# Two plain chunks instead of three in each of four FFNs, with the input of the fast chunks prepared beside the first

## The diff under test

PLAIN falls from 3 to 2, so each FFN has two plain chunks and nine fast ones. VectorE normalises all of x and forms the first turns inside the first plain chunk; before, it did this in the second. ScalarE rounds the normalised x right after the two gate tiles of the first chunk. GpSimd forms the low parts of the turns ahead of each of the last three units and behind the last; before, the first one had two units more behind it. The order of the sums of weights beside the down tiles and the order of the hidden halves and PSUM banks follow. The part up to the first turn:

```diff
-PLAIN = 3
+PLAIN = 2
...
-        FAST_BANK = (None, 0, 0, 2, 0)
+        FAST_BANK = (None, 2, 2, 2, 2)
...
-                for stop, k in zip((end - 5, end - 2, end - 1, end) if part else (end - 5, end - 4, end - 1, end), range(4)):
+                for stop, k in zip((end - 3, end - 2, end - 1, end) if part else (end - 5, end - 4, end - 1, end), range(4)):
...
-                    down((chunk - 1) % 2)
+                    down((PLAIN - chunk) % 2)
...
+            def first_gate_tiles():
+
+                gate_tiles(False)
+                for k in range(4):
+                    round_xn(k)
+
...
             def ffn_chunks(next_layer=LAYERS):
 
-                def first_chunk(m):
+                def second_chunk(m):
                     if m == 0:
-                        hidden_hi(0, 1)
-                    round_xn(2 * m)
-                    round_xn(2 * m + 1)
-
-                gate_tiles(True, first_chunk)
+                        hidden_hi(1, 1)
+                    round_turns(m)
+
+                gate_tiles(True, second_chunk)
                 if next_layer < LAYERS:
                     load_layer(next_layer)
                 tick()
-                round_turns(0)
+                round_turns(2)
                 pass_v()
-                second_up(1)
-                tick()
-                hidden_hi(1, 1)
-                pass_v(4)
-                tick()
-                pass_v(4)
-                gate_tiles(True, lambda m: round_turns(1 + m))
                 tick()
                 round_turns(3)
+                hidden_hi(0, 0)
                 pass_v()
-                second_up(0)
...
-            def ffn_chunks(g):
-
-                def first_beside(n):
+            def first_ffn_up(g):
+
+                def beside(n):
                     if n == 0:
-                        normalise_x(g, 2)
-                        normalise_x(g, 3)
+                        normalise_x(g, 0)
                     if n == 1:
+                        for k in range(1, 4):
+                            normalise_x(g, k)
+                    if n == 2:
                         make_turns(0)
 
-                normalise_x(g, 0)
-                normalise_x(g, 1)
-                ffn_up(1, first_beside)
-                dve.drain()
-                add_tiles(ffn_out)
+                ffn_up(1, beside)
+
+            def ffn_chunks():
+
                 make_turns(1)
-
-                def second_beside(n):
-                    if n < 2:
-                        make_turns(2 + n)
-                    if n == 2:
+                ffn_up(0, lambda n: make_turns(2 + n) if n < 2 else None)
+
+                def beside(n):
+                    if n == 0:
                         dve.wait_ge(turns_ready, 4 * c.part.n + 1)
                         sums("gate", 0, 2, 0)
-
-                def third_beside(n):
+                    if n == 2:
+                        sums("gate", 2, 3, 0)
                     if n == 4:
-                        sums("gate", 2, 3, 0)
-                    if n == 5:
                         dve.wait_ge(turns_ready, 4 * c.part.n + 3)
                         sums("gate", 3, 4, 0)
                     if n == 6:
                         sums("up", 0, 1, 0)
 
-                ffn_up(0, second_beside)
-                dve.drain()
-                add_tiles(ffn_out, beside=third_beside)
+                dve.drain()
+                add_tiles(ffn_out, beside=beside)
...
-                ffn_up(0)
+                first_ffn_up("ffn1_g")
                 layer_columns(layer)
-                ffn_chunks("ffn1_g")
+                ffn_chunks()
```

More of the change, by code:

```diff
@@ L2292, in _ @@
                 decay_rates()
-                gate_tiles(False)
+                first_gate_tiles()
                 pass_v()
-                second_up(0)
+                second_up(1)
                 ffn_chunks()
@@ L3450, in _ @@
                 take_rt()
-                ffn_up(0)
-                ffn_chunks("ffn2_g")
+                first_ffn_up("ffn2_g")
+                ffn_chunks()
                 if layer + 1 < LAYERS:
```

## The computation

```python
D_FF_2 = 2816

def swiglu(x, w_gate, w_up, w_down):
    return (jax.nn.silu(x @ w_gate) * (x @ w_up)) @ w_down

def second_block(x, ...):
    for l in range(DEPTH_2):   # 2
        x = x + 0.5 * swiglu(rms_norm_2(x, ffn1_norm[l]), ffn1_w_gate[l], ffn1_w_up[l], ffn1_w_down[l])
        ...
        x = x + 0.5 * swiglu(rms_norm_2(x, ffn2_norm[l]), ffn2_w_gate[l], ffn2_w_up[l], ffn2_w_down[l])
    return x
```

## The kernel as it stood

| | |
|---|---|
| time, median of 3 runs (lowest to highest) | 3311.72 us (3311.39 to 3312.14) |
| span of the profiled execution | 3309.8 us |
| PE busy | 3294.3 us, 100% |
| DVE / ACT / POOL busy | 69% / 46% / 66% |
| chain that ended last | PE 87%, DVE 5%, DVEq 4%, issue 1% |
| POOL low part of a weight unit formed in arena, 128x512 | 514 instructions, 1533 ns each |
| granted TensorE clock | full in all 40 slices |

### Its profile

The page is one execution under the profiler, slowest core; times in us unless marked ns, Lnnn a source line. Parts: engine busy times, 40 slices in busy tenths (PEclk is TensorE's granted clock), DMA queues, the critical chain, the costliest instruction groups (busy, mean ns, idle before and its releaser), DMA issues.

```text
span 3309.8 us, 54409 instructions
## 1 busy us (share of the span) xinstructions
PE 3294.3 (100%) x18310; PEld 2817.0 (85%) x18310; DVE 2267.4 (69%) x3503; ACT 1533.1 (46%) x2141; POOL 2194.1 (66%) x2139
## 2 busy tenths in 40 slices
PE   9999999999999999999999999999999999999999
PEld 5888778899889997888888999889987888888998
DVE  8887685888877778714435887777878334247877
ACT  4365664434443336735634333533347445534333
POOL 6443445877778886553356988688875543468886
PEclk9999999999999999999999999999999999999999
DMA  5221453322232223332223322233223222223232
GB/s 224 89 71 64 166 183 111 123 101 98 86 110 96 101 91 105 98 121 69 73 89 105 115 101 101 81 110 114 94 84 114 90 102 71 83 96 108 102 111 98
DMA packets 94488, 343.40 MB, mean 104 GB/s; under 512 B 10609, under 2 KB 11249, under 8 KB 93954
## 3 DMA queue, kind: packets, MB, share of 16 engines
q1 hardware_dynamic: 86978, 312.11, 26.8%
q10 hardware_dynamic: 7360, 29.29, 2.7%
HBM read 335.03 MB, written 2.13 MB: 102 GB/s over the span
## 4 chain that ended last, share of the span: by engine, by line
PE 87%; DVE 5%; DVEq 4%; issue 1%; ACT 1%; DMA 1%; ACTq 0%; SPq 0%
PE ps L685 26%; PE ps L687 26%; PE ps L686 26%; DVEq L2561 2%; PE ps L852 1%; PE ps L853 1%; PE ps L854 1%; PE ps L1387 1%; PE ps L1369 1%; PE ps L934 1%; DMA arena<-in_mod_w 1%; DVE arena L2761 1%; PE ps L1378 1%; DVEq L2783 0%; PE ps L793 0%
## 5 line engine op out<-in xcount | busy, mean ns | idle before, releaser
L631 POOL TENSOR_TENSOR w_lo<-raw,w_hi 128x256 fp32r<-128x256 f32 (+1 forms) x1468 | 1306.3, 921 | 907.9 <-ACT w_hi L1475 905.5
L685 PE MATMUL ps<-a_hi,w_lo 128*128 128x512 f32 (+1 forms) x2728 | 1021.0, 374 | 0.8 <-DVE a_lo L2424 0.3
L687 PE MATMUL ps<-a_hi,w_hi 128*128 128x512 f32 (+1 forms) x2728 | 1006.8, 369 | 0.0
L686 PE MATMUL ps<-a_lo,w_hi 128*128 128x512 f32 (+1 forms) x2728 | 1006.7, 369 | 0.0
L631 POOL TENSOR_TENSOR w_lo<-arena,w_hi 128x512 fp32r<-128x512 f32 x514 | 775.1, 1533 | 180.0 <-ACT w_hi L2074 119.8
L685 PEld LDWEIGHTS ps<-a_hi,w_lo 128*128 128x128 f32 x2728 | 514.1, 188 | 100.5 <-issue 17.1
L687 PEld LDWEIGHTS ps<-a_hi,w_hi 128*128 128x128 f32 x2728 | 514.1, 188 | 87.8
L686 PEld LDWEIGHTS ps<-a_lo,w_hi 128*128 128x128 f32 x2728 | 514.6, 189 | 80.8 <-issue 0.5
L1475 ACT ACTIVATE w_hi<-raw 128x1024 fp32r<-128x1024 f32 x321 | 336.6, 1053 | 323.9 <-PE ps L687 304.8
L685 PE MATMUL ps<-b_hi,w_lo 128*128 128x512 f32 (+1 forms) x1052 | 390.0, 371 | 0.6 <-POOL w_lo L631 0.2
L2074 ACT ACTIVATE w_hi<-arena 128x1024 fp32r<-128x1024 f32 x192 | 203.7, 1061 | 402.3 <-PE ps L687 402.3
(11 more groups left out here) (365 smaller groups left out, 4977.3 us busy)
## 6 DMA issues: line engine op xcount, KB each, us to landing
raw<-in_stream SPq DMA_DIRECT2D x419, 512.0 KB, 3.2
arena<-in_stream SPq DMA_DIRECT2D x148, 512.0 KB, 3.4
arena<-in_mod_w ACTq DMA_DIRECT2D x32, 512.0 KB, 3.9
arena<-in_mod_w SPq DMA_DIRECT2D x16, 512.0 KB, 11.5
arena<-arena ACTq DMA_DIRECT2D x16, 256.0 KB, 3.7
arena<-cum_rows ACTq DMA_DIRECT2D x2, 2048.0 KB, 9.8
xres<-in_x_t SPq DMA_DIRECT2D x4, 512.0 KB, 5.3
arena<-in_first SPq DMA_DIRECT2D x8, 256.0 KB, 11.8
```

Source lines behind the costliest of these rows:

```text
L631: last = pool.tensor_tensor(to[:, at], of[:, at], hi[:, at].bitcast(F32), ALU.subtract)
L685: pe.matmul(out, lo, x_hi, start=start, stop=False)
L686: pe.matmul(out, hi, x_lo, start=False, stop=False)
L687: return pe.matmul(out, hi, x_hi, start=False, stop=stop)
```

## A guess before measuring

The prediction took TensorE to set the end, with 87% of the span in the chain of waits. From 3311.7 us it took 7.6 us for four swaps and added 39 us of waits: 3343 us, range 3314 to 3364 us.

## Measured

Run time went up by 1.0%.

| | before | after |
|---|---|---|
| time, median of 4 runs each (lowest to highest) | 3311.80 us (3311.39 to 3312.14) | 3345.74 us (3345.31 to 3346.36) |
| span of the profiled execution | 3309.8 us | 3344.0 us |
| PE / DVE / POOL busy | 100% / 69% / 66% | 99% / 69% / 66% |

The ratio after to before is 1.0103, with a 95% interval of 1.0091 to 1.0114: the changed kernel is 34 us slower.

What follows compares the result with a forecast made beforehand.

Steps and rivals of the forecast that it cites:

- The swap: In each of four FFNs, a plain chunk (32.6 us on TensorE) becomes a fast one (30.7 us), taking away 1.9 us.
- The first gate tile of the second chunk: Scaled on VectorE behind eight normalisations and two rounds of sums, some 11 us late, starving TensorE by 3 to 6 us.
- Eight normalisations and four rounds of turn sums: VectorE's work after the inverse root, at 0.68 us and about 5.5 us each, 27 us beside two chunks' tiles.
- the late unit: Next weight unit, rounded by ScalarE only after the second chunk's first gate tile; GpSimd's low part then needs 3.7 us.
- 6 to 14 us of waiting in each FFN: TensorE's predicted wait in each of the four FFNs, 39 us in all at the likeliest.
- GpSimd's row: Four low parts of turns and three of units, 7.4 us a pair against TensorE's 5.4 us a unit, leaving no lead.
- the late scaling: VectorE scales the second chunk's first gate tile some 11 us late, delaying ScalarE's rounding of the next weight unit.
- The way to the other side: VectorE and GpSimd run uncontended and units rounded ahead cover the delay, leaving only the 7.6 us gain: 3304 us; faster 0.12.

## Afterwards

### Why the prediction was right

The forecast was 3343 us with a range of 3314 to 3364 us; the kernel took 3345.7 us, 34 us more than the 3311.8 us before.

The main cause: beside two plain chunks, VectorE's normalisation and turn sums and GpSimd's low parts no longer fit. In the last FFN there were 71.8 us from the first scaling by the inverse root to the first fast product before, and TensorE was busy throughout. One plain chunk less takes 32.6 us of TensorE's work out of that and leaves 39 us, but the first fast product came only 47.4 us behind the scaling. In the last FFN, from the first scaling by the inverse root to the first fast products, the chain of waits ran 22 us on VectorE and 33 us on GpSimd and never over TensorE, which lost 42.1 us in the four FFNs where it lost 1.9 us before. With three of four sums per turn left out on VectorE the kernel took 3332.1 us, with the turns' low parts cut short on GpSimd 3335.6 us, and with both 3318.6 us. So the two reliefs gave back 13.6 and 10.1 us alone and 27.2 us together, of the 34 us.

- **The swap is worth 1.9 us in each FFN.** The prediction took 144 matmuls at 0.227 us for a plain chunk and 168 at 0.118 us with 48 at 0.227 us for a fast one, 7.6 us in all. Right: with what TensorE lost in the FFNs taken off, the spans of six kernels with two plain chunks are 3301.6 us in the mean, and those of two with three are 3307.9 and 3308.8 us, 6.8 us apart with a scatter of about 2 us. The matmuls from which it read the full-width pace (at 3072.77 us of the trace before) are in the down part of a fast chunk and not, as it said, in the plain stretch, where the pace is the same.
- **The first gate tile of the second chunk is scaled some 11 us late, and TensorE starves for 3 to 6 us.** Right: the tile was scaled 9.4 us behind the matmul that ended it in the last FFN (3015.8 to 3025.2), and about 12 us in the first FFN, where VectorE has 4.2 us of columns for the mixer in between. TensorE then waited 3.5 us for the unit in two of the FFNs and 6.3 us in the other two. GpSimd's low part of the unit took 3.45 us there. The prediction had 3.7 us, from a mean of 0.92 us that mixes pieces of 128x256 (0.855 us) with wider ones.
- **Eight normalisations and four rounds of turn sums take 27 us.** Too much: they took 5.9 us and, in the last FFN, 4.5, 4.5, 3.7 and 5.0 us, 23.6 us together. The price came from a round in which GpSimd was busy almost throughout; in three of the four here it stood still for a part, and beside an idle GpSimd VectorE is faster (0.43 us for a sum against 0.81 us).
- **Behind the late unit GpSimd has four turns and three units in a row, 7.4 us a pair, and enters the fast chunk with no lead.** In kind right: in the last FFN it subtracted without a gap from 3027.6 to 3060.6, over the first fast units. In size too much: the first turn was done before the late unit, three pairs were left, and they took 7.2, 6.2 and 6.9 us. TensorE's waits for GpSimd there were short, 0.2 to 0.4 us at fast units and 1.1 and 1.3 us at down units of the first two FFNs, about 4 us in all four FFNs.
- **6 to 14 us of waiting in each FFN, 39 us in all.** Right in sum, 12.4, 9.0, 11.9 and 8.8 us, 42.1 us, but in part by luck. With 3 to 6 us at the late unit, the prediction left the rest of each 6 to 14 us to GpSimd's row, which cost about 1 us an FFN. Two parts that were not in the reasoning filled the place. The unit before was late as well, by 0.8 to 0.9 us, since ScalarE rounded it only behind the four tiles of the normalised x. And the long waits slowed TensorE's clock: in the last FFN 14 matmuls behind the wait of 3.5 us started 0.43 us apart, which cost 14 x 0.20 = 2.8 us. All waits in the four FFNs come to some 28 us; the other 14 us of lost time are mostly this slower pace and the slow starts behind each wait. That GpSimd's row cost little may be because TensorE was itself held back by then; no run shows it alone.
- **Where the prediction put the weight.** It told the late scaling as the start of the loss and GpSimd's row as what follows. The order alone is not the cause. With the first gate tile scaled 4.5 us earlier the wait at its unit fell from 3.5 to 0.7 us and came back as 3.9 us at the next unit, 3345.9 us in all; with both gate tiles scaled ahead of the later turns the kernel took 3348.3 us. An order that moves GpSimd's row too was not tried. What is true of the order is its other half: preparing beside the first chunk cost 17.8 us by itself where three plain chunks were kept (3329.8 us). Going on from there to two chunks added 15.9 us (3345.7 less 3329.8) although the swap itself gives back about 7 us, so some 23 us of loss belong to the missing third chunk.
- **The way to the other side** was that the uncontended pace and the units rounded ahead would cover the delay, 3304 us. It didn't come: TensorE waited 3.5 us behind a tile that was 9.4 us late, so the units rounded ahead covered a part of one delay, and not two engines that were both behind.

Of the 34.2 us between the two profiled spans, 42.1 less 1.9 less 7.6 us are 32.6 us; where the other 1.6 us come from is open.

### What to carry to other kernels

When a change shortens the stretch in which helper engines prepare the next stage, add up each helper's work in that stretch and set it against the bottleneck engine's time there; the shares over the whole span (69% and 66% here, before and after) say nothing of it. If two helpers feed one another and both are full, moving an instruction ahead can just move the wait to the next unit, as it did in both orders tried here; less work on both engines is what gave the time back. A gain of 1.9 us a stage doesn't pay for filling up the only slack of two engines.

### What the runs showed of the hardware

- VectorE and GpSimd slow each other. GpSimd's low part of 128 x 256 took 0.74 us in the mean where VectorE stood still and 0.93 us where it was busy throughout, over the whole trace of the changed kernel. On VectorE one of the turns' sums, also 128 x 256, took 0.43 us while GpSimd had nothing to do and 0.81 us while it was subtracting, in the timeline of the changed kernel (GpSimd idle from 3025.0 to 3027.6):

```profile
3021.80 0.81 DVE L2923 TENSOR_TENSOR arena<-arena 128x256 f32<-128x256 f32 x1
...
3026.86 0.43 DVE L2923 TENSOR_TENSOR arena<-arena 128x256 f32<-128x256 f32 x1
3027.36 0.42 DVE L2925 TENSOR_TENSOR arena<-arena 128x256 f32<-128x256 f32 x1
3027.86 0.80 DVE L2927 TENSOR_TENSOR arena<-arena 128x256 f32<-128x256 f32 x1
```

The Trainium skill, page "SBUF — State Buffer", section "Who interferes with whom", states that a VectorE instruction with two SBUF inputs contends with a GpSimd instruction that reads SBUF; by that rule and by this trace the two are in each other's way. So a relief of one of them speeds up the other as well, and the two single reliefs don't separate the engines cleanly; no run here does.

- TensorE's granted clock fell to 0.50 (1.2 GHz) behind a wait of 3.5 us, and matmuls of 512 columns then started 0.427 us apart; with the turns' low parts cut short they kept their pace behind a wait of 2.8 us (granted clock 1.00). With both gate tiles scaled first, two waits of 3.0 us were followed by 6 and 7 starts at 0.43 us, in one FFN at once and in another 1.6 us later. With both engines relieved, a wait of 2.1 us was followed by 7 such starts in one FFN (granted clock 0.50) and by none in another (1.00). So the length of the wait alone doesn't decide it. The Trainium skill, page "TensorE: Matmul & The Clock Gate", section "Wait — 56ns, not 53.3ns?", gives 426.7 ns from start to start for 512 columns at the lower clock, which the trace agrees with, and 215.7 ns at the full one, where this trace has 227 ns and the measurement decides.
